# Gate and up weights of six of 32 experts handed over by halves

### What does this kernel compute?

```python
def run_block(args):
    xb, e = args
    hid = jax.nn.silu(xb @ w_gate[e]) * (xb @ w_up[e])   # (.., 1024) @ (1024, 512)
    return hid @ w_down[e]                               # (.., 512) @ (512, 1024)

ys = lax.map(run_block, (xs, blk_expert)).reshape(n_slots, D)
out = jnp.zeros((T + 1, D), jnp.float32).at[slot_tok].add(
    ys.astype(jnp.float32) * slot_gate[:, None])[:T]
```

### What was edited?

Experts 3, 4, 5 and 29, 30, 31 have their gate and up matrices loaded as halves: both first halves, then both second halves, and TensorE waits for the first halves ahead of k = 0 and for the second ahead of k = 4. For experts 3, 4 and 5 the first halves are issued when the first half of the product of expert 0, 1 or 2 is done (`gate_up_half`), the second when all of it is. The loop of SyncE is one turn shorter, and its last turn is written out. In expert 31 the turning of expert 30 and the combining of expert 29 move from behind the gate and up product to the middle of it.

```diff
+HALVED = (3, 4, 5, 29, 30, 31)
...
+            def load_halves(e, b, lo):
+                for m in range(2):
+                    s = 3 * b + m
+                    src = expert_w[m][e:e + 1].rearrange("e p n -> p (e n)")
+                    sp.dma_start(arena[:, s * SLOT + lo:s * SLOT + lo + SLOT // 2], src[:, lo:lo + SLOT // 2]) \
+                        .then_inc(sem(f"slot{s}" if lo else f"upper{m}_{e}"), 16)
+
             def refill(e, b, freed_gate_up, freed_down):
 
-                sp.wait_ge(gu_full, freed_gate_up)
-                load_matrix(e + BODY, b, 0)
-                load_matrix(e + BODY, b, 1)
+                if isinstance(e, int) and e + BODY in HALVED:
+                    if e < BODY:
+                        sp.wait_ge(sem("gate_up_half"), e + 1)
+                        load_halves(e + BODY, b, 0)
+                        sp.wait_ge(gu_full, freed_gate_up)
+                        load_halves(e + BODY, b, SLOT // 2)
+                    else:
+                        sp.wait_ge(gu_full, freed_gate_up)
+                        load_halves(e + BODY, b, 0)
+                        load_halves(e + BODY, b, SLOT // 2)
+                else:
+                    sp.wait_ge(gu_full, freed_gate_up)
+                    load_matrix(e + BODY, b, 0)
+                    load_matrix(e + BODY, b, 1)
...
-            with sp.Fori(1, LOOPS - 1) as it:
+            with sp.Fori(1, LOOPS - 2) as it:
                 for b in range(BODY):
                     refill(it * BODY + b, b, it * BODY + (b + 1), it * BODY + b)
-            for b in range(PEELED - 1):
-                e = (LOOPS - 1) * BODY + b
-                refill(e, b, e + 1, e)
+            for e in range((LOOPS - 2) * BODY, EXPERTS - 1 - BODY):
+                refill(e, e % BODY, e + 1, e)
...
-            def gate_up(b, wu, wg, ready=None):
-
-                for k in range(KD):
+            def gate_up(b, wu, wg, ready=None, ks=range(KD)):
+
+                for k in ks:
...
-                if e < EXPERTS - 1:
+                if e not in HALVED:
                     both()
...
-                    if e == EXPERTS - 1 and k == 0:
+                    if e in HALVED and k == 0:
                         for m in range(2):
-                            pe.wait_ge(sem(f"last_upper{m}"), 16)
-                    if e == EXPERTS - 1 and k == KD // 2:
+                            pe.wait_ge(sem(f"upper{m}_{e}"), 16)
+                    if e in HALVED and k == KD // 2:
                         both()
 
-                gate_up(b, slot(3 * b + 1), slot(3 * b), ready).then_inc(gu_full, 1)
+                mm = gate_up(b, slot(3 * b + 1), slot(3 * b), ready, range(KD // 2))
+                if e < BODY:
+                    mm.then_inc(sem("gate_up_half"), 1)
+                if e == EXPERTS - 1:
+                    turn((b - 1) % BODY).then_inc(t_full, 1)
+                    pe.wait_ge(y_moved, e - 1)
+                    combine((b - 2) % BODY)
+                gate_up(b, slot(3 * b + 1), slot(3 * b), ready, range(KD // 2, KD)).then_inc(gu_full, 1)
 
             def finish(e, b, uses, second=False, third=False):
 
                 b1, b2 = (b - 1) % BODY, (b - 2) % BODY
-                pe.wait_ge(hid_ready, e)
-                turn(b1).then_inc(t_full, 1)
-                if not second:
-                    pe.wait_ge(y_moved, e - 1)
-                    combine(b2, first=third)
+                if e != EXPERTS - 1:
+                    pe.wait_ge(hid_ready, e)
+                    turn(b1).then_inc(t_full, 1)
+                    if not second:
+                        pe.wait_ge(y_moved, e - 1)
+                        combine(b2, first=third)
```

More of the change, by code:

```diff
@@ L460, in _ @@
                 refill(b, b, b + 1, b or None)
-            with sp.Fori(1, LOOPS - 1) as it:
+            with sp.Fori(1, LOOPS - 2) as it:
                 for b in range(BODY):
                     refill(it * BODY + b, b, it * BODY + (b + 1), it * BODY + b)
-            for b in range(PEELED - 1):
-                e = (LOOPS - 1) * BODY + b
-                refill(e, b, e + 1, e)
+            for e in range((LOOPS - 2) * BODY, EXPERTS - 1 - BODY):
+                refill(e, e % BODY, e + 1, e)
             last, b = EXPERTS - 1, PEELED - 1
             sp.wait_ge(gu_full, last - BODY + 1)
[L469 to L475, removed]
+            load_halves(last, b, 0)
+            load_halves(last, b, SLOT // 2)
             sp.wait_ge(y_full, last - BODY)
```

### What does the profiler show before the change?

How to read it: one execution, slowest core, us unless ns; L and a number is a source line. 1 busy time by engine, 2 the same in 40 slices (tenths; PEclk the granted TensorE clock), 3 DMA queues, 4 the chain that set the end, 5 groups by cost and what they waited for, 6 DMA issues and landing times.

```text
span 971.2 us, 13212 instructions
## 1 busy us (share of the span) xinstructions
PE 916.2 (94%) x5178; PEld 543.4 (56%) x5178; DVE 280.2 (29%) x740; ACT 203.4 (21%) x487; POOL 190.9 (20%) x318
## 2 busy tenths in 40 slices
PE   6999997999999999899889889999999999999996
PEld 4788685554344444344334333477766548688544
DVE  2399824310111110010010010134035436260334
ACT  2354513310000000000000000132115511011540
POOL 0177400121111111011111110032002301023221
PEclk8899999999999999999999999999999999999999
DMA  9995974679999999999999999991400934402001
GB/s 357 428 428 240 403 302 186 248 301 429 428 426 428 426 429 428 426 428 428 426 429 426 428 428 423 428 384 53 173 2 1 377 154 173 165 9 87 0 1 43
DMA packets 22378, 286.12 MB, mean 295 GB/s; under 512 B 2482, under 2 KB 3250, under 8 KB 4402
## 3 DMA queue, kind: packets, MB, share of 16 engines
q1 hardware_dynamic: 21600, 283.99, 70.5%
q10 hardware_dynamic: 722, 1.33, 0.4%
HBM read 284.26 MB, written 1.05 MB: 294 GB/s over the span
## 4 chain that ended last, share of the span: by engine, by line
PE 72%; DMA 22%; DVE 2%; POOL 1%; issue 1%; SPq 1%; ACT 1%; POOLq 0%; DVEq 0%
PE bank L976 23%; DMA arena<-in_w_expert_up 19%; PE bank L1197 16%; PE bank L1214 6%; PE bank L1407 4%; PE bank L1224 3%; DMA arena<-in_w_glu 3%; PE bank L1354 3%; PE bank L1185 1%; PE bank L1540 1%; PE bank L1059 1%; PE bank L1386 1%; PE bank L1371 1%; PE bank L989 1%; PE bank L1438 1%
## 5 line engine op out<-in xcount | busy, mean ns | idle before, releaser
L1197 PE MATMUL bank<-arena 128*64 128x512 f32 x1024 | 229.4, 601 | 22.1 <-DMA arena<-in_w_expert_up 22.1
L976 PE MATMUL bank<-arena 128*128 128x256 f32 (+1 forms) x1056 | 225.3, 374 | 2.4 <-ACT arena L828 1.4
L976 PEld LDWEIGHTS bank<-arena 128*128 128x128 f32 x1056 | 195.2, 190 | 31.1 <-issue 5.5
L1197 PEld LDWEIGHTS bank<-arena 128*64 128x64 f32 x1024 | 79.7, 138 | 167.8 <-issue 167.7
L1214 PE MATMUL bank<-arena 128*64 128x512 f32 x512 | 116.9, 598 | 0.8 <-ACT arena L798 0.8
L1849 DVE TENSOR_TENSOR arena<-bank,arena 64x512 f32<-64x512 f32 x32 | 21.8, 683 | 281.0 <-ACT arena L794 280.9
L798 ACT ACTIVATE arena<-bank 128x512 f32<-128x512 f32 x32 | 19.1, 598 | 387.4 <-PE bank L1206 387.4
L1214 PEld LDWEIGHTS bank<-arena 128*64 128x64 f32 x512 | 34.1, 136 | 65.8 <-issue 65.8
L554 POOL COPY der<-arena 128x4 f32 (+1 forms) x30 | 5.7, 189 | 319.0 <-PE bank L1206 297.0
L1224 PE MATMUL bank<-arena 64*128 64x256 f32 x512 | 65.8, 386 | 0.8 <-DVE arena L1852 0.8
L1649 DVE SCALAR_TENSOR_TENSOR bank<-arena,par,bank 128x256 f32<-128x256 f32 x152 | 61.9, 483 | 0.6
(11 more groups left out here) (245 smaller groups left out, 814.0 us busy)
## 6 DMA issues: line engine op xcount, KB each, us to landing
arena<-in_w_expert_down SPq DMA_DIRECT2D x32, 2048.0 KB, 30.7
arena<-in_w_expert_gate SPq DMA_DIRECT2D x31, 2048.0 KB, 25.7
arena<-in_w_expert_up SPq DMA_DIRECT2D x31, 2048.0 KB, 30.2
arena<-in_w_ada SPq DMA_DIRECT2D x11, 2048.0 KB, 31.5
arena<-in_w_kv SPq DMA_DIRECT2D x4, 2048.0 KB, 15.5
arena<-in_w_in_b SPq DMA_DIRECT2D x4, 2048.0 KB, 8.3
arena<-in_w_glu SPq DMA_DIRECT2D x3, 2048.0 KB, 37.3
arena<-in_w_uq SPq DMA_DIRECT2D x4, 1152.0 KB, 14.1
```

The source lines that it names most:

```text
L976: mm = pe.matmul(bank[part:part + m, at:at + n], w[:, k, lo:lo + m], rhs[:, k0 + k, :], start=(k == 0), stop=(k == tiles - 1))
L1197: mm = pe.matmul(GU_BANK[half * WIN:(half + 1) * WIN, :], xw[b][:, k, :], w[:, k, :], start=(k == 0), stop=(k == KD - 1), skip_group_check ...
```

### What were the times without the change?

| what | value |
|---|---|
| median of 3 runs | 970.4 us |
| the profiled execution | 973.34 us, span 971.2 us |
| PE busy | 916.2 us, 94% |
| gate and up products, L1197 | 229.4 us busy, 22.1 us idle before, for in_w_expert_up |
| down products, L1214 | 116.9 us busy |
| DMA in slices 10 to 25 (243 to 631 us) | 384 to 430 GB/s |
| chain: L976, DMA in_w_expert_up, L1197 | 23%, 19%, 16% |

### What did the forecast say?

The experts were taken as bound by TensorE from about 230 to 405 us, then by the weight stream at 428 GB/s. Gains of 1.5 us in front and 4.7 us behind summed to 6.2 us: 964.2 us, range 961.8 to 967.2.

### Faster or slower?

Run time stayed within half a per cent, down by 0.39%.

The changed kernel takes 967.23 us, the median of 6 runs (966.08 to 968.18), against 971.07 us before (6 runs beside it, 969.76 to 972.39). The ratio is 0.9961, interval 0.9951 to 0.9971: 3.8 us faster, between 2.8 and 4.8 us. Forecast were 6.2 us and 964.2 us; the time lies at the upper edge of the range of 961.8 to 967.2 us, just outside it. The profiled execution took 967.06 us, with a span of 964.9 us.

What follows compares the result with a forecast made beforehand.

Steps and rivals of the forecast that it cites:

- the back: Experts 29 to 31 by halves, with turning and combining filling expert 31's wait: the down products end 4.7 us sooner.
- expert 30's product: Gate and up product starting at 598.02 after a 2.27 us wait, taking 8.78 instead of about 7.1 us.
- the front: Gate of expert 5 half issued about 3.5 us earlier, closing the stream's hole at 214 to 218 us: about 1.5 us.
- the last terms: After expert 31's product ends near 617.2: down 3.65, turn and combine 2.8, down 3.65, ending near 627.6 instead of 632.3.
- the weights bind: Experts bound by TensorE from about 230 to 405 us, after that by the weights, streaming at 428 GB/s.
- the next issue: The issue at 227.63, not released earlier, leaves a small new hole in the stream of some 0.5 us.
- The halves and the moved turning: First halves of experts 29 and 30 run while second halves land; turning and combining fill expert 31's wait.
- Nothing behind the experts: Behind the last down products nothing waits for weights, so the 4.7 us gained at the end of the experts holds.
- The feared way to no gain: Halves move slower or land together, expert 30 still starts near 598 after an idle wait: about 970 us; within 0.3% 0.08.

### Why was the prediction too high?

**Main cause of the gain.** The gain is work of TensorE that no longer waits at the back. With the back of the change alone (experts 29 and 30 by halves, turning inside expert 31's product) the kernel was 3.5 us faster (ratio 0.9964, interval 0.9952 to 0.9976), with the whole change 3.8 us. In a second execution of the kernel before, TensorE waited 1.33 us for expert 29's weights and 1.67 us for expert 30's, 3.0 us in all; after the change it waits for no weights behind the start of expert 28's product, and works through from 574.0 to 626.0 us.

**The step that failed: expert 30's product was counted at 8.78 us, with a wait of 2.27 us, as what the kernel usually does.** The forecast took 4.7 us for the back from the one execution that had this. There TensorE's granted clock was 0.81 over the product, which is a stretch at 1.2 GHz and the rest at 2.4 GHz. In a second execution of the same kernel the wait was 1.67 us, the product took 7.09 us at a granted clock of 1.00, and the time from expert 0's product to the last down product was 452.18 instead of 454.42 us, 2.24 us less. In two executions of a kernel with only experts 3, 4 and 5 handed over early by halves, and 29 and 30 whole as before, expert 30 also took 7.09 us, after 1.46 and 1.47 us. From the start of expert 28's product to the last down product these three have 58.2 to 58.4 us, the execution of the forecast 60.62, and the two of the changed kernel 55.41 and 55.56: the back gains 2.8 us against the usual, and 5.2 us only against the exception. How often the exception comes is not shown beyond these four traces. Two things in the profile before spoke of it. From expert 16 on all the other products but one (expert 18, 8.78 us after a wait of 2.06) took about 7.1 us, after waits of 1.3 to 1.7 us or none. And the profiled execution took 973.34 us against a median of 970.4: a gain read in an execution 2.9 us longer than the median was taken off the median.

The 2.24 us are about the whole difference between the 6.2 us forecast and the 3.8 us measured, but that near match is in part luck, as other differences offset each other: the early halves of experts 3, 4 and 5 (the front) were to bring 1.5 us and brought less, and in the traces the changed kernel came to expert 0's product sooner, which no part of the forecast had. Two slips in the working weigh little: the last terms add up to 627.3 us and not 627.6 (617.2 + 3.65 + 2.8 + 3.65), and the weights bind from 391 us on (expert 16 waits 1.50 us) and not from 405.

The Trainium skill (TensorE: Matmul & The Clock Gate, Part 1: The HAM clock gate) says that a gate passes all or half of the 2.4 GHz pulses by how busy TensorE has lately been, and that the number of slow products at a kernel's start differs from run to run of one kernel. The traces show such a difference in the middle of a kernel: 8.78 and 7.09 us for the same product, after waits of 2.27 and 1.67 us, in two executions of the same kernel.

**The front closed its hole, but its lead is not shown to reach the end whole.** Forecast were 1.5 us from issuing half of expert 5's gate and up weights earlier, so that the stream does not run dry at 214 to 218 us; all of this lead was to move the end. That hole of 2.0 us did close, but the next issue, released no earlier, left a new one of 0.75 us where 0.5 us were counted: 1.25 us of lead. In four traces with the front expert 6's weights landed 1.3 us sooner after the start of expert 0's product than in four without it. The first part of expert 28's weights was still 1.3 us sooner, but the last part, for which TensorE waits, only 0.16 us on average. By the times, the front alone measured 0.7 us (interval -0.2 to 1.6) and, in a second set, 1.3 us (0.4 to 2.2). How much of that is the closed hole stays open: in the traces expert 0's product began 1.7 us sooner on average with the front, and nothing that the front changes lies ahead of it.

The Trainium skill (DMA: Bandwidth & Descriptors, Why a DMA increments its semaphore by 16 and not by 1) says that a transfer runs on up to 16 engines that finish independently, and that only all 16 increments mean that the data has landed. The traces agree: the 16 increments of one load were spread over 1.7 to 2.6 us at expert 6 and 3.6 to 5.6 us at expert 28, with the stream at 420 to 434 GB/s in every 10 us between.

**The halves and the moved turning did what was forecast, and work together.** The back without the moved turning was 1.4 us faster than before (interval 0.4 to 2.3), with it 3.5 us (2.3 to 4.7). By halves alone, expert 31's second half waited 1.31 us for its weights; with the turning and combining in that place it waited for nothing.

**What else was said held.** Nothing behind the experts took longer for want of weights: from the end of the last down product to the end of the span the traces before and after both have 338.9 us. The feared way to no gain, that halves land together and expert 30 still starts late after an idle wait, did not come: in the changed kernel expert 30 started without a wait.

### What carries over to other kernels?

Before a wait or a slow product at one place is counted as a gain, compare it with its neighbours of the same form and the profiled execution with the median: an exception counts only as often as it comes (here in one of four traces), however cleanly the trace shows it. Where a stream of weights sets the pace, using the last matrices by halves is worth at most the waits that stand ahead of them, here 2.8 of 3.0 us in the traces, and less without other work to put between the halves, here 1.4 us instead of 3.5. A lead given to a stream early helps only as far as the slowest part of each transfer keeps it, here 0.16 of 1.3 us on average at expert 28.

### What was not expected of the hardware?

Products of the same form ran at the lower clock after some waits of more than 2 us and not after others. These rows of TensorE's timeline are from the kernel after and, in the second fence, from the one with only experts 3, 4 and 5 handed over early by halves:

```profile
477.17 7.09 PE L1210 MATMUL bank<-arena 128*64 128x512 f32 x32 [1.49 <-DMA arena<-in_w_expert_up]
...
493.43 9.98 PE L1210 MATMUL bank<-arena 128*64 128x512 f32 x32 [3.05 <-DMA arena<-in_w_expert_up]
```

```profile
491.76 7.09 PE L1210 MATMUL bank<-arena 128*64 128x512 f32 x32 [2.37 <-DMA arena<-in_w_expert_up]
...
551.09 8.78 PE L1210 MATMUL bank<-arena 128*64 128x512 f32 x32 [2.08 <-DMA arena<-in_w_expert_up]
```

A wait of 2.37 us left the product at 7.09 us, one of 2.08 us was followed by 8.78 and one of 3.05 us by 9.98 us, at granted clocks of 1.00, 0.81 and 0.71 over the three products. While the weights bind, such a product costs the end little, since the next waits take it up (behind the 9.98 us the next product waited for nothing and the one after for 0.27 us); at expert 30 of the kernel before, behind which TensorE binds, it cost its whole 1.69 us.

The start of expert 0's product lay between 171.82 and 174.81 us in the eight traces, though no kernel differs in its work ahead of it. The four lowest are those with experts 3, 4 and 5 by halves; whether that is chance is not shown. This is 3 us of scatter in front of everything that the change touches, so two traces here have to be compared from that product on, and not by their spans: 1.2 us of the 6.3 us between the two first spans were won ahead of the change.
